# Modulation weights in half-height slabs, and a new order of the first loads of a one-core diffusion step

## What was changed

Each modulation slab holds 512 rows (four chunks of 128) by 512 columns in place of 1024 rows by 256 columns, still 8 KB for each partition; two sets of four slabs add up in the same bank, and the host lays the matrix out to suit. The loads of the gate weights (`bd`) and of `wz` go from ScalarE's queue to GpSimd's, behind a wait for x and the positions. x is loaded ahead of `vec`. The decay's polynomial goes from the head of ScalarE's and VectorE's programs to behind the first modulation, and one memset goes from VectorE to GpSimd.

```diff
@@ gpsimd
+            pool.memset(A[2][:, 0:C * WPAD], 0.0).then_inc(sem("xpad_zero"), 1)
+            pool.wait_ge(x_in, 16)
+            pool.wait_ge(pos_in, 16)
+            pool.wait_ge(sem("bd_zero"), 1)
+            for kind, w in enumerate((rg_wa, rg_wi)):
+                for d in range(2):
+                    for half in range(2):
+                        pool.dma_start(bd[64 * half:64 * half + 64, 2 * d + kind, :, 64 * half:64 * half + 64],
+                                       w[0, d].rearrange("(c two) i j -> two i c j", two=2)[half]).then_inc(bd_in, 16)
+            pool.dma_start(wz_flat[:, :], gla_w_z).then_inc(sem("wz_in"), 16)
@@ scalar
+            act.dma_start(xT[:, :, :], x_t).then_inc(x_in, 16)
             act.dma_start(vec[:, :], vecs).then_inc(vec_in, 16)
-            act.dma_start(xT[:, :, :], x_t).then_inc(x_in, 16)
             act.dma_start(A[1][:, 0:C * TS].rearrange("p (c t) -> p c t", c=C), pos_t).then_inc(pos_in, 16)
...
-            act.dma_start(wz_flat[:, :], gla_w_z).then_inc(sem("wz_in"), 16)
-            act.wait_ge(sem("bd_zero"), 1)
-            for kind, w in enumerate((rg_wa, rg_wi)):
-                for d in range(2):
-                    for half in range(2):
-                        act.dma_start(bd[64 * half:64 * half + 64, 2 * d + kind, :, 64 * half:64 * half + 64],
-                                      w[0, d].rearrange("(c two) i j -> two i c j", two=2)[half]).then_inc(bd_in, 16)
-
-            link(act.activation(lamv[:, 0, :], vec[:, V_LAM:V_LAM + 2 * C], ACT.Abs))
-            act.activation(lamv[:, 1, :], lamv[:, 0, :], ACT.Exp, scale=-1.0).then_inc(sem("lam_exp"), 1)
...
                 for s in range(2):
                     modulate_segment(0, c, s)
+            link(act.activation(lamv[:, 0, :], vec[:, V_LAM:V_LAM + 2 * C], ACT.Abs))
+            act.activation(lamv[:, 1, :], lamv[:, 0, :], ACT.Exp, scale=-1.0).then_inc(sem("lam_exp"), 1)
             act.wait_ge(sem("xpad_zero"), 1)
@@ tensor, ada_slabs
-                    o = four // 4 % 2 * SW
-                    for c in range(C):
+                    rows_of = four // 4 % 2 * 4
+                    for c in range(4):
                         for a in range(four, four + 4):
                             s, k = a % 4, PLACE["ada", a]
                             if c == 0:
                                 wait_slab(k)
-                            mm = pe.matmul(out[32 * s:32 * s + 2, o:o + SW], cond[:, c, :], slab[SLOT[k]][:, c, :],
-                                           start=False, stop=(c == C - 1), skip_group_check=True)
-                            if c == C - 1:
+                            mm = pe.matmul(out[32 * s:32 * s + 2, :], cond[:, rows_of + c, :],
+                                           slab_flat[SLOT[k]][:, c * 512:(c + 1) * 512],
+                                           start=False, stop=(c == 3), skip_group_check=True)
+                            if c == 3:
                                 mm.then_inc(sem("ada_used"), 1)
@@ vector
-            dve.wait_ge(sem("lam_exp"), 1)
...
-            dve.tensor_scalar(dec4[:, :], s, RG_C / 2, None, ALU.mult).then_inc(sem("dec_ready"), 1)
-
             dve.wait_ge(x_in, 16)
             dve.wait_ge(pos_in, 16)
@@ vector, modulation
-                    src = bank[4][:, i * SW:(i + 1) * SW].rearrange("p (f s x) -> p s f x", f=2, s=4)[:, :, :, 0:2]
+                    src = bank[4].rearrange("p (f s x) -> p s f x", f=4, s=4)[:, 2 * i:2 * i + 2, :, 0:2]
...
             first_norm(0)
             modulation(0)
-            dve.memset(A[2][:, 0:C * WPAD], 0.0).then_inc(sem("xpad_zero"), 1)
+            dve.wait_ge(sem("lam_exp"), 1)
...
+            dve.tensor_scalar(dec4[:, :], s, RG_C / 2, None, ALU.mult).then_inc(sem("dec_ready"), 1)
@@ host
+    def row_halves(w):
+        w = w.reshape(DEPTH, 2, 4, P, 3, 4, 512)
+        return w.transpose(0, 4, 1, 5, 3, 2, 6).reshape(DEPTH, 24, P, 2048)
...
-        "ada_w": slabs(a["ada_w"]), "peer_wq": slabs(a["peer_wq"]),
+        "ada_w": row_halves(a["ada_w"]), "peer_wq": slabs(a["peer_wq"]),
```

More of the change, by code:

```diff
@@ L1266, in modulation @@
                     b = vec[:, V_ADAB + layer * 48 + m * C:V_ADAB + layer * 48 + (m + 1) * C]
-                    src = bank[4][:, i * SW:(i + 1) * SW].rearrange("p (f s x) -> p s f x", f=2, s=4)[:, :, :, 0:2]
-                    ins = dve.tensor_tensor(mods[:, m * C:(m + 1) * C, :].rearrange("p (s f) x -> p s f x", f=2), src,
-                                            b.rearrange("p (s f) -> p s f", f=2).unsqueeze(3).to_broadcast([P, 4, 2, 2]),
+                    src = bank[4].rearrange("p (f s x) -> p s f x", f=4, s=4)[:, 2 * i:2 * i + 2, :, 0:2]
+                    ins = dve.tensor_tensor(mods[:, m * C:(m + 1) * C, :].rearrange("p (s f) x -> p s f x", f=4), src,
+                                            b.rearrange("p (s f) -> p s f", f=4).unsqueeze(3).to_broadcast([P, 2, 4, 2]),
                                             ALU.add)
@@ L1487, in _ @@
             modulation(0)
-            dve.memset(A[2][:, 0:C * WPAD], 0.0).then_inc(sem("xpad_zero"), 1)
+            dve.wait_ge(sem("lam_exp"), 1)
+            e, den, w, w2, s = (lamv[:, i, :] for i in (1, 2, 3, 4, 0))
+            link(dve.tensor_scalar(den, e, 2.0, None, ALU.add))
+            link(dve.reciprocal(den, den))
+            link(dve.tensor_tensor(w, e, den, ALU.mult))
+            link(dve.tensor_tensor(w2, w, w, ALU.mult))
+            link(dve.tensor_scalar(s, w2, 1.0 / 17, 1.0 / 15, ALU.mult, ALU.add))
+            for k in (13, 11, 9, 7, 5, 3, 1):
+                link(dve.tensor_tensor(s, s, w2, ALU.mult))
+                link(dve.tensor_scalar(s, s, 1.0 / k, None, ALU.add))
+            link(dve.tensor_tensor(s, s, w, ALU.mult))
+            link(dve.tensor_scalar(den, vec[:, V_LAM:V_LAM + 2 * C], -1.0, 0.0, ALU.mult, ALU.max))
+            link(dve.scalar_tensor_tensor(s, s, 2.0, den, ALU.mult, ALU.add))
+            dve.tensor_scalar(ndec8[:, :], s, -RG_C, None, ALU.mult)
+            dve.tensor_scalar(dec4[:, :], s, RG_C / 2, None, ALU.mult).then_inc(sem("dec_ready"), 1)
             for c in range(C):
```

## The program it belongs to

```python
def pre_mod(x, g, shift, scale):
    return rmsnorm(x, g) * (1 + scale) + shift

def ada_mod(cond, w, b):                       # w: 1024 x 6144, one per layer
    m = (jax.nn.silu(cond) @ w + b).reshape(cond.shape[0], 6, 1024)
    return [m[:, i, None, :] for i in range(6)]

xs = x_sample + grid_pos_embed(...)            # xp = x_prompt
for l in range(2):
    mod = ada_mod(...)                         # once for the prompt, once for the sample
    h = pre_mod(x, norm1_g[l], mod[0], mod[1])
    x = x + mod[2] * mixer(h)                  # l = 0: RG-LRU, with
                                               #   r, i = sigmoid(block_diag(xc, wa)), sigmoid(block_diag(xc, wi))
                                               #   log_a = -8 * r * softplus(-lam)
                                               # l = 1: gated linear attention
    x = x + mod[5] * peer(pre_mod(x, norm2_g[l], mod[3], mod[4]))
# peer: 8 heads x 16 experts per token; rows of peer_u and peer_v are gathered by index
```

## The kernel as it stood

| | |
|---|---|
| time, median of 3 runs (lowest to highest) | 2448.76 us (2441.51 to 2449.2) |
| the profiled execution: time, span | 2444.73 us, 2442.8 us |
| busy: PE, DVE, POOL, ACT | 1688.1, 1540.5, 857.1, 708.8 us |
| DMA in all | 938.81 MB, mean 384 GB/s |
| x and the positions: issue at, us to landing | 1.21 us, 11.2 us; 1.67 us, 15.7 us |
| first four modulation slabs: fourth one landed, last matmul begins | 20.0 us, 24.4 us |
| first input projection begins | 59.2 us |
| first gather of expert rows issued | 288.8 us |

### One profiled run, no edit

The page is one execution under the profiler, slowest core; times in us unless marked ns, Lnnn a source line. Parts: engine busy times, 40 slices in busy tenths (PEclk is TensorE's granted clock), DMA queues, the critical chain, the costliest instruction groups (busy, mean ns, idle before and its releaser), DMA issues.

```text
span 2442.8 us, 28417 instructions
## 1 busy us (share of the span) xinstructions
PE 1688.1 (69%) x10316; PEld 835.4 (34%) x10316; DVE 1540.5 (63%) x3961; ACT 708.8 (29%) x1733; POOL 857.1 (35%) x775
## 2 busy tenths in 40 slices
PE   3998685875576666666665688988687555655555
PEld 1554453441232233332332244544354211211112
DVE  2334465666777667766666777675476767776763
ACT  1180222212243334322212344542332222221212
POOL 0000132444343343334444433334244444444441
PEclk8999897888887888787887788999798877767866
DMA  7885298999999999999999999999699999999994
GB/s 273 311 315 234 113 421 327 413 420 421 421 420 421 420 421 421 391 417 420 421 421 420 412 405 396 396 418 417 271 421 422 421 421 421 418 421 421 416 421 189
DMA packets 138572, 938.81 MB, mean 384 GB/s; under 512 B 19105, under 2 KB 24737, under 8 KB 24769
## 3 DMA queue, kind: packets, MB, share of 16 engines
q0 software_dynamic: 110592, 805.36, 79.7%
q1 hardware_dynamic: 22752, 127.62, 13.2%
q10 hardware_dynamic: 5088, 4.02, 0.6%
HBM read 934.30 MB, written 2.63 MB: 384 GB/s over the span
## 4 chain that ended last, share of the span: by engine, by line
DMA 40%; PE 35%; DVE 14%; issue 4%; ACT 4%; POOL 3%; ACTq 1%; SPq 0%; POOLq 0%; DVEq 0%
DMA arena<-in_peer_uv,idx 39%; PE psum L1227 14%; DVE arena L1551 6%; PE psum L942 5%; PE psum L976 4%; POOL arena L600 3%; PE psum L1066 3%; PE psum L1143 2%; PE psum L1056 1%; ACT diag L882 1%; PE psum L910 1%; ACTq L621 1%; PE psum L1180 1%; PE psum L1015 1%; PE psum L1122 1%
## 5 line engine op out<-in xcount | busy, mean ns | idle before, releaser
L600 POOL DMA_INDIRECT arena<-in_peer_uv,idx x768 | 853.1, 1111 | 1544.1 <-PE psum L1227 1064.7
L1551 DVE SCALAR_TENSOR_TENSOR arena<-arena,xtok 128x1024 f32<-128x1024 f32 x768 | 933.1, 1225 | 598.8 <-DMA arena<-in_peer_uv,idx 590.6
L1227 PE MATMUL psum<-arena,diag 64*64 64x512 f32 x6144 | 938.4, 751 | 515.5 <-ACT diag L882 481.7
L1227 PEld LDWEIGHTS psum<-arena,diag 64*64 64x64 f32 x6144 | 275.4, 166 | 1044.1 <-issue 1037.8
L876 ACT ACTIVATE gelu<-dots 128x4 f32<-128x4 f32 x192 | 39.4, 205 | 1271.3 <-DVE arena L1551 1271.2
L882 ACT ACTIVATE diag<-ident,wts 128x64 f32<-128x64 f32 x768 | 212.9, 338 | 79.9 <-DVE wts L1564 77.3
L976 PE MATMUL psum<-arena,wbuf 128*128 128x256 f32 (+1 forms) x1024 | 199.2, 352 | 30.6 <-DMA wbuf<-in_peer_wq 24.3
L976 PEld LDWEIGHTS psum<-arena,wbuf 128*128 128x128 f32 x1024 | 167.9, 207 | 93.9 <-issue 54.2
L876 ACT ACT_TABLE_LOAD x75 | 96.2, 1283 | 1.3
L1066 PE MATMUL psum<-wbuf,arena 128*128 128x256 f32 x384 | 91.0, 391 | 6.0 <-DMA wbuf<-in_gla_w_in 6.0
L1066 PEld LDWEIGHTS psum<-wbuf,arena 128*128 128x128 f32 x384 | 72.1, 193 | 34.9 <-issue 16.2
(11 more groups left out here) (223 smaller groups left out, 1638.6 us busy)
## 6 DMA issues: line engine op xcount, KB each, us to landing
wbuf<-in_peer_wq SPq DMA_DIRECT2D x24, 1024.0 KB, 9.3
wbuf<-in_gla_w_in SPq DMA_DIRECT2D x24, 1024.0 KB, 9.2
arena<-in_ada_w SPq DMA_DIRECT2D x17, 1024.0 KB, 6.3
wbuf<-in_ada_w SPq DMA_DIRECT2D x16, 1024.0 KB, 8.6
arena<-in_peer_uv,idx POOLq DMA_INDIRECT x768, 15.0
keys<-in_ada_w SPq DMA_DIRECT2D x8, 1024.0 KB, 8.0
wbuf<-in_gla_w_out SPq DMA_DIRECT2D x8, 1024.0 KB, 10.0
score_p<-in_ada_w SPq DMA_DIRECT2D x7, 1024.0 KB, 7.1
```

What stands on the lines that cost most here:

```text
L600: pool.indirect_dma_start(row[n % RS], None, rows_of, bass.IndirectOffsetOnAxis(ap=rows[:, j:j + 1], axis=0)).then_inc(row_in[n % RS], 16)
L1227: mm = pe.matmul(acc[a][i * CH:(i + 1) * CH, cc], diag[m % TOPK % DS][r, :], row[m % RS][r, D + half * 512:D + (half + 1) * 512], start=first,
L1551: dve.scalar_tensor_tensor(row[n % RS][:, 0:D], row[n % RS][:, 0:D], 1.0, x_of[t], ALU.mult, ALU.mult, accum_out=dots[i2][:, i:i + 1]).the ...
```

## Timing with the edit

Run time stayed within half a per cent, down by 0.31%.

The changed kernel takes 2434.28 us (median of 15 runs, 2431.13 to 2438.98); the kernel before, timed beside it in 15 runs, takes 2441.14 us (2434.8 to 2449.2). The ratio is 0.9969 with a 95% interval from 0.9957 to 0.9981: about 7.6 us less, with 4.6 to 10.5 us inside the interval. The 2448.76 us that the prediction started from were the median of three runs that lay high in that spread.

What follows compares the result with a forecast made beforehand. The prediction took the path through ScalarE's queue to the first input projection as the bound, with the seventh and eighth slab next. It summed 2448.8 - 17 (earlier projection) - 1 (slab shape) to about 2431 us, range 2423 to 2442 us.

Steps and rivals of the forecast that it cites:

- The hold was ScalarE's queue: Start-up: ScalarE's gate loads until 36.1 us, then the polynomial, delay adding the positions to 42.79 us; TensorE waits 18.63 us.
- Additions and squares by 22 us, sums of squares from 25 to 32 us: Before the first projection: additions and squares done by about 22 us, TensorE's sums of squares from 25 to about 32 us.
- The seventh and eighth slab near 33.5 us: Next limit on the first projection: these slabs, issued at 24.80 us and needing about 8.8 us, land near 33.5 us.
- 8.4 were forecast: From the start of the second slab set to the first input projection 8.4 us pass, as before.
- forecast at 42 us: The first input projection begins near 42 us in place of 59.2 us.
- The first projection, and the first gather with it, 17 us earlier: The first input projection begins 17 us earlier, and the gathers behind start sooner by the same amount.
- The profile of before taken as what every execution does: The forecast's base: one profile's first input projection at 59.20 us, from which the 17 us gain was taken.
- The shift comes through to the end: After the first projection: TensorE busy to about 197 us, the slab stream keeps up, gathers start sooner by the same 17 us.
- The slab shape is worth at most 1 us: Modulation slabs: same bytes and columns in half as many matmuls, counted at most 1 us.
- 2431 us was forecast: Whole kernel: 2448.8 - 17 - 1, about 2431 us, with a range from 2423 to 2442 us.
- The chance of 0.87: Whole kernel: chance of being faster by over 0.3%; within 0.3% had 0.10, slower 0.03.
- The feared way to a slower end: GpSimd's queue delivers gate weights past 121 us, so the mixer waits; with 25 us of waiting, about 2474 us.

## Review

### Why the prediction was right in direction and range, and which steps missed

**The hold was ScalarE's queue: right.** The prediction said that ScalarE's issue of the gate loads, and the polynomial behind it, kept the positions waiting that had landed by 17.4 us. With only the gate loads and `wz` moved to GpSimd's queue the kernel took 2434.27 us, ratio 0.9968 (0.9954 to 0.9982), against 0.9969 (0.9957 to 0.9981) for the whole change. That is the main cause of the measured gain: the issue of the eight gate loads took ScalarE 20 to 28 us, in which it ran nothing else, and it took GpSimd, which has nothing to do there, 5.7 us. The polynomial's place does not matter once ScalarE's queue is free: with it still at the head, it was done some 3.7 us before the positions landed. The Trainium skill, "DMA: Bandwidth & Descriptors", section "Rules for kernel authors", says that spreading DMAs over the issuing engines saves only issue time. The trace agrees on what is saved, with the number beside it (28.5 us of issue against 5.7 us), and here the issue time was the whole gain.

**Additions and squares by 22 us, sums of squares from 25 to 32 us: right.** These are the additions of the positions to x and the squares for the first norm. Measured: additions at 17.67 us, squares done by 21.5 us, sums from 25.27 to 30.7 us.

**The seventh and eighth slab near 33.5 us: missed by 3.7 us.** These two slabs of modulation weights, the last of the second set of four, were to be the next limit of the first input projection; the later of them was in use from 37.25 us. The prediction took a median landing time of 8.8 us from the profile before and did not ask what else would be in flight. The change moves 1 MB of gate weights in 256-byte rows into just that time, and from 27 to 31 us the DMA engines were busy at only 150 to 230 GB/s. With the gate loads issued at 45 us instead, the slabs were there at 31.7 us, the queue ran at some 420 GB/s, the first projection began at 38.7 us in place of 45.4, and the time fell to 2425.96 us. The Trainium skill, "DMA: Bandwidth & Descriptors", section "Specifications", puts the smallest transfer for full rate at 512 bytes. By that the 256-byte rows should run below it, and the trace agrees: from 24 to 36 us the gate loads and `wz` took 45.8% of the engines' time for 1.05 MB, and the slabs 55.2% for 2.41 MB. At the slabs' rate the 1.05 MB would have taken some 2.9 us of the engines' time in place of 5.5 us, by an estimate from these shares; so by this estimate about half of the hold is the bytes themselves. That the small rows are the other half is argued, as no run loaded the same bytes in long rows. With 8.2 us from there to the first projection (8.4 were forecast), its start, forecast at 42 us, became 45.4 us.

**The first projection, and the first gather with it, 17 us earlier: missed.** By the profiles of before and after it was 13.8 us at the first projection and 13.6 us at the first gather, for the reason just told.

**The profile of before taken as what every execution does: missed, and likely the larger miss.** The sum took 59.2 us as the start of the first projection. The last of ScalarE's gate loads is issued in 0.7 us in some executions and in 9.3 us in others: of four profiles that load the gates from ScalarE's queue (three of the kernel before, one with the new slab shape alone put into it), two show the first projection at 59.2 and 59.4 us and two at 50.7 and 51.1 us. The gain at the first gather is therefore about 13.6 us against one kind of execution and 5.3 us (280.5 - 275.2) against the other. Cut at 2442 us, the 44 runs of the kernel before fall into 25 with a median of 2438.85 us and 19 with one of 2447.13 us, 8.3 us apart, near the 8.5 us between the first gathers. The measured 6.9 us between the medians lies between the two gains. That the time of a run tells its start is an inference; it was seen in the four profiled runs: 2444.73 and 2445.3 us with the late start, 2440.61 (the slab shape alone) and 2432.83 us with the early one. The 12 runs of the slab shape alone do leave a gap, with 5 up to 2440.61 us and 7 from 2445.01 us; the 44 of the kernel before leave none at 2442 us, and halves of any wide spread lie some way apart. Kernels without gate loads in ScalarE's queue spread less, but still over 5.6 to 9.8 us in 6 to 15 runs, against 12.0 us with the slab shape alone and 20.4 us in the 44 runs, so part of the spread has other causes. So the two starts are shown, and how often each comes is not.

**The shift comes through to the end: right in the main, with some 3 us open.** The prediction let the gathers, and the end with them, come sooner by the same amount. With 31 copies put into ScalarE's program, so that the first gather came 13.4 us later, the changed kernel's time rose by 12.6 us, to 2446.88 us. But from the first gather to the end of the span the kernel before took 2150.4 to 2154.5 us in three profiles, and the whole change, as it is, with the 31 copies or with the gate loads at 45 us, took 2157.5 to 2158.9 us in one profile each. So the change may itself give back 3 us or more behind the first gather, a term that the prediction put at nothing. Against it stands that the kernel with the copies, whose first gather comes at 288.6 us, takes no longer than the slower 19 runs of the kernel before (2447.13 us). The same program varies by 4 us behind the first gather, and whether the change loses anything there stays open.

**The slab shape is worth at most 1 us: not contradicted.** Alone it measured a ratio of 1.0004 (0.9989 to 1.0019), which is too wide to tell 1 us from nothing. Beside the profile of the kernel before that had the same short issue of gate loads, its first gather came 2.9 us later (283.3 against 280.5 us), in one execution each.

**The time.** 2431 us was forecast and 2434.28 us measured, inside the range. That closeness is luck for the most part: the forecast took 18 us from a median of three that was 7.6 us above the later one, and the change brought 7, so that two errors nearly cancel. The chance of 0.87 was for a kernel faster by over 0.3%; the measured 0.31%, with an interval from 0.19 to 0.43%, stands on that line. The feared way to a slower end, gate weights that come late from GpSimd's queue, did not show: issued by 24 us, or even from 45 us, they delayed nothing that could be seen.

### What to carry to other kernels

Read the issue rows of every engine's queue, not only the busy time: here eight loads split into small rows held their issuing engine for 20 to 28 us, and they belonged on an engine that had nothing to do. When such a load is moved, ask what it will now be in flight with, and place it where no one waits for the large transfers beside it. Before a start-up stage is costed from one profile, look at the spread of the times, and where it is as wide as the forecast gain, profile the same kernel again: three profiles of one program showed two starts here, and a gain must be weighed over both.

### What the runs showed of the hardware

The length of an issue may hang on the order of two queues. Of the eight gate loads in ScalarE's queue five or six were issued in some 0.7 us each; the fourth took 12.7 us, the fifth 2.8 or 2.9 us, and the last 9.3 us or more in some executions and 0.7 us in others. In the two profiles with the long last issue, ScalarE's last gate load came after SyncE's fourth new slab load (26.77 us after 26.14 us, 26.92 after 26.32) and took 9.4 and 9.3 us; in the two with the short one it came just ahead of it (26.79 before 26.86, 27.02 before 27.10) and took 0.7 us. The last gate load in the chain that ended last, in a profile of the kernel before with the long issue:

```profile
26.77 9.37 ACTq L621
```

And in one with the short issue:

```profile
27.02 0.66 ACTq L621
```

So a set of slabs that TensorE releases 0.6 to 0.9 us earlier may have cost 8.5 us at the first gather. Four profiles agree on this order; no run forced it, so it stays an observation.

TensorE's second set of slabs ran mostly at the lower of its two clocks (1.2 GHz, of 2.4) in the changed kernel, after waits of 3.1 and 0.63 us for the slabs: the granted clock was 0.61 of full speed from 37.2 to 41.4 us, and the 26 matmuls behind the last slab took 5.2 us. With the gate loads later it waited 0.35 us, the clock was 1.00 from 31.7 to 34.6 us, and the same 26 matmuls took 3.6 us. So part of what the late slabs cost, some 1.6 us, was paid in clock. The row of the changed kernel (TensorE's clock is the third number from the end):

```profile
37.20:41.40 4.20, 4.15 (x24) 0.73 (x25) 0.30 (x1) 0.00 (x0) 0.00 (x0) 0.61 0.98 406
```

And with the gate loads later:

```profile
31.70:34.60 2.90, 2.89 (x25) 0.70 (x26) 2.87 (x3) 0.00 (x0) 0.00 (x0) 1.00 1.00 424
```
